# Routing on unnormed turned tokens, norm gains on gathered rows, and expert weights in half units

**Profiler page.** One profiled execution on the slowest core, in us unless ns is written; L12 is line 12 of the kernel. 1 busy time (PEld: TensorE's weight loads), 2 busy tenths in 40 slices (PEclk: granted clock), 3 DMA queues, 4 the chain that ended last, 5 costly groups with the idle time before them and its releaser, 6 DMA issues.

```text
span 2375.4 us, 30462 instructions
## 1 busy us (share of the span) xinstructions
PE 2122.1 (89%) x12990; PEld 1524.1 (64%) x12990; DVE 1107.5 (47%) x1850; ACT 731.2 (31%) x1327; POOL 58.4 (2%) x88
## 2 busy tenths in 40 slices
PE   7977999999979889999998689998999789998998
PEld 7865433333348644343342668998997678898996
DVE  4664232222245633222222457666554456666554
ACT  4741110000025311000000445543443445543442
POOL 2000000000000000000000000010000000010000
PEclk9977999999979889999999789999999889999999
DMA  8107999999964389999999422454555423454551
GB/s 303 72 36 266 428 428 427 427 428 428 428 249 142 136 345 428 427 428 427 428 428 385 169 71 103 142 184 163 178 178 177 160 71 113 152 198 157 184 178 71
DMA packets 127627, 602.36 MB, mean 254 GB/s; under 512 B 5580, under 2 KB 24144, under 8 KB 102784
## 3 DMA queue, kind: packets, MB, share of 16 engines
q1 hardware_dynamic: 122592, 589.32, 62.7%
q10 hardware_dynamic: 3920, 9.89, 1.2%
q0 software_dynamic: 976, 1.15, 0.3%
HBM read 599.29 MB, written 1.05 MB: 253 GB/s over the span
## 4 chain that ended last, share of the span: by engine, by line
PE 68%; DMA 16%; DVE 12%; ACT 3%; issue 1%; SPq 0%; ACTq 0%; DVEq 0%
PE ps L1333 12%; PE ps L423 9%; PE ps L424 9%; PE ps L425 9%; DMA rx<-in_w_up 8%; DMA ring<-in_w_up 8%; PE ps L1368 6%; DVE CL L405 2%; PE ps L436 2%; PE ps L438 2%; PE ps L437 2%; PE ps L519 2%; DVE ARm L934 2%; PE ps L2664 2%; PE ps L2666 2%; PE ps L2665 2%
## 5 line engine op out<-in xcount | busy, mean ns | idle before, releaser
L423 PE MATMUL ps<-XTH,CH 128*128 128x256 f32 x1456 | 427.3, 293 | 40.6 <-DVE CL L405 31.5
L405 DVE TENSOR_TENSOR CL<-ring,CH 128x1024 fp32r<-128x1024 f32 x284 | 333.4, 1213 | 266.1 <-ACT CH L400 266.0
L424 PE MATMUL ps<-XTL,CH 128*128 128x256 f32 x1456 | 420.2, 289 | 0.0
L425 PE MATMUL ps<-XTH,CL 128*128 128x256 f32 x1456 | 419.8, 288 | 0.0
L400 ACT ACTIVATE CH<-ring 128x1024 fp32r<-128x1024 f32 x284 | 282.9, 1045 | 119.3 <-PE ps L2666 60.7
L423 PEld LDWEIGHTS ps<-XTH,CH 128*128 128x128 f32 x1456 | 288.4, 198 | 46.4 <-DVE CL L405 33.7
L424 PEld LDWEIGHTS ps<-XTL,CH 128*128 128x128 f32 x1456 | 288.4, 198 | 0.5
L425 PEld LDWEIGHTS ps<-XTH,CL 128*128 128x128 f32 x1456 | 287.9, 198 | 0.0
L1333 PE MATMUL ps<-rx,ARM 128*64 128x512 f32 x1024 | 249.1, 610 | 30.8 <-DMA rx<-in_w_up 19.2
L1333 PE MATMUL ps<-ring,ARM 128*64 128x512 f32 x1024 | 242.6, 600 | 23.9 <-DMA ring<-in_w_up 14.5
L1349 DVE TENSOR_TENSOR ARM<-ARM,ps 128x512 f32<-128x512 f32 x32 | 22.0, 688 | 453.6 <-PE ps L1333 453.6
(11 more groups left out here) (401 smaller groups left out, 3634.8 us busy)
## 6 DMA issues: line engine op xcount, KB each, us to landing
ring<-in_w_gate SPq DMA_DIRECT2D x32, 2048.0 KB, 23.5
ring<-in_w_up SPq DMA_DIRECT2D x32, 2048.0 KB, 26.8
rx<-in_w_down SPq DMA_DIRECT2D x32, 2048.0 KB, 27.1
rx<-in_w_gate SPq DMA_DIRECT2D x32, 2048.0 KB, 26.3
ring<-in_w_down SPq DMA_DIRECT2D x32, 2048.0 KB, 27.1
rx<-in_w_up SPq DMA_DIRECT2D x32, 2048.0 KB, 26.6
ring<-in_w_ffn SPq DMA_DIRECT2D x30, 2048.0 KB, 8.0
ring<-in_w_in SPq DMA_DIRECT2D x14, 2048.0 KB, 8.8
```

Of the source, the lines that this page charges most:

```text
L405: v.e.tensor_tensor(pc.lo[:, cs], pc.ap[:, cs], pc.hi[:, cs].bitcast(F), ALU.subtract).then_inc(dve_done, v.put("lo", pc.k))
L423: p.e.matmul(o, pc.hi[:, c, n0:n0 + 128], src[0][:, c, :], start=c == 0, stop=False)
L424: p.e.matmul(o, pc.hi[:, c, n0:n0 + 128], src[1][:, c, :], start=False, stop=False)
L425: m = p.e.matmul(o, pc.lo[:, c, n0:n0 + 128], src[0][:, c, :], start=False, stop=c == nk - 1)
```

**Timings so far.**

| what | value |
|---|---|
| median of three runs | 2375.05 us (2371.9 to 2380.11) |
| the profiled execution: its time, its span | 2377.15 us, 2375.4 us |
| TensorE matmuls busy | 2122.1 us (89%) |
| VectorE busy | 1107.5 us (47%) |
| ScalarE busy | 731.2 us (31%) |
| read from HBM | 599.29 MB, 253 GB/s over the span |
| chain that ended last, by engine | PE 68%, DMA 16%, DVE 12%, ACT 3%, issue 1% |
| largest group on it | expert gate and up products (L1333), 12% |

**Task.**

```python
y = jnp.dot(jnp.concatenate([y_mix, y_mem], axis=-1), w_o[i])
x = layer_norm(DEEPNORM_ALPHA * x + y, ln1_g[i], ln1_b[i])
f = hierarchical_moe(x, ...)                 # the part that the change is about
x = layer_norm(DEEPNORM_ALPHA * x + f, ln2_g[i], ln2_b[i])

# hierarchical_moe
g_logits = jnp.dot(t, w_rg).astype(jnp.float32) + b_rg
g_idx = jnp.argmax(g_logits, axis=-1)
e_logits = (jnp.dot(t, w_re) + b_re).reshape(n_tok, N_GROUPS, EXPERTS_PER_GROUP)
top_v, top_i = lax.top_k(e_logits[rows, g_idx], EXPERT_TOPK)
top_w = jax.nn.softmax(top_v, axis=-1) * g_w[:, None]
for g in range(N_GROUPS):
    h = silu(einsum('td,edf->tef', t, w_gate[g])) * einsum('td,edf->tef', t, w_up[g])
    out = out + einsum('tef,efd->td', h * combine[:, g, :, None], w_down[g])
```

**Modification.**

- The tokens are turned before they are normed, and the router's products take the turned raw sums; its weights are multiplied by the norm's gain once at the start (`dve_router`), and mean, scale and bias are put in afterwards. X itself is shifted and scaled on ScalarE, and its gain and bias follow in four VectorE operations behind the first gather.
- The gathered rows get gain and bias as they leave PSUM, a feature column at a time.
- The w_o products come in another order, with the turning and the logits of token tile 0 among them. The picking of groups and experts is done for all four groups at once, group and expert steps alternating; the expert weights are worked out after the first one-hot tile.
- Each 2 MB load of an expert weight becomes two of 1 MB with semaphores of their own, freed half by half. The extra slots wait only for the last w_o product.
- The last pair's down product, its sums and its return are interleaved by halves of the width, and the flag for overfull experts is read before them.

```diff
self.ap = slot.ap[:, 0:a * n].rearrange("p (a n) -> p a n", a=a)
+        self.parts = [slice(h * a // halves, (h + 1) * a // halves) for h in range(halves)]
+        self.nth = []
+        for h in range(halves):
+            slot.loads[h] += 1
+            self.nth.append(slot.loads[h])
...
+        def dve_router():
+            b = mix_area(0, 6836, 288).rearrange("p (c n) -> p c n", c=8)
+            v.wait_ge(route_in, ROUTE_IN)
+            for l in range(2):
+                w = WR[:, 288 * l:288 * l + 288].rearrange("p (c n) -> p c n", c=8)
+                v.own()
+                v.e.tensor_tensor(b, w, bc_end(GF[:, l, 1, :], 36), ALU.mult).then_inc(dve_done, v.put())
+                v.own()
+                v.e.tensor_tensor(w, w, bc_end(GF[:, l, 0, :], 36), ALU.mult).then_inc(dve_done, v.put("router", l))
+                v.e.reduce_sum(RB[:, l, 1, :], b.rearrange("p c n -> p n c"), AX.X).then_inc(dve_done, v.put())
+                v.own()
+                v.e.reduce_sum(RB[:, l, 0, :], w.rearrange("p c n -> p n c"),
+                               AX.X).then_inc(dve_done, v.put("router parts"))
...
+        WO_ORDER = [(0, 0), (0, 1), (1, 0), (1, 1), (2, 0), (3, 0), (2, 1), (3, 1)]
         def pe_out(l):
             ys = tuple(eights(t) for t in MIX[l][2])
-            for n in range(4):
+            for n, t in WO_ORDER:
                 pc = p_piece(f"mix{l}", W_O[l] + n)
-                for t in range(2):
-                    p_toks((f"wo{l}", n, t), pc, t, ys, [6, 7, 0, 1, 2, 3, 4, 5] if l == 0 else list(range(8)), f"y{l}")
+                p_toks((f"wo{l}", n, t), pc, t, ys, [6, 7, 0, 1, 2, 3, 4, 5] if l == 0 else list(range(8)), f"y{l}",
+                       between=(lambda: pe_logits(l, 0)) if (n, t) == (3, 1) else None)
+                if (n, t) == (2, 1):
+                    pe_raw(l, 0)
+            pe_raw(l, 1)
+            pe_logits(l, 1)
             p.name("end", "mix", l)
+        def pe_raw(l, t):
+            sv = X[:, t, :].rearrange("p (d c) -> p c d", c=8)
+            p.wait_ge(dve_done, v.at(f"wo{l}", 3, t))
+            for c0 in (0, 4):
+                b = take((f"xt{l}", t, c0))
+                for c in range(4):
+                    m = p.e.transpose(b[:, c * 128:c * 128 + 128], sv[:, c0 + c, :], C("ident"))
+                m.then_inc(pe_done, p.put(f"xt{l}", t, c0))
+        def pe_logits(l, t):
+            m = moes[l]
+            b = take(("logits", l, t))
+            for c in range(8):
+                if c % 4 == 0:
+                    p.wait_ge(act_done, a.at(f"xt{l}", t, c))
+                i = p.e.matmul(b[0:36, 0:128], m.wr[:, c, :], m.XT[:, c, t * 128:t * 128 + 128], start=c == 0, stop=c == 7)
+            i.then_inc(pe_done, p.put("logits", l, t))
         def act_out(l):
...
+        def act_raw(l, t):
+            m, s = moes[l], small(f"sd{t}", 1)
+            x = X[:, t, :]
+            for c0 in (0, 4):
+                a_plain(turned_part(m.XT, t, c0), tile(f"xt{l}", t, c0).rearrange("p (c t) -> p c t", c=4), f"xt{l}", t, c0)
+                if c0 == 0:
+                    a_layer_norm(f"ln1 {l}", t)
+            a_plain(m.LT[0:36, t * 128:t * 128 + 128], tile("logits", l, t)[0:36, 0:128], "logits", l, t)
+            a.wait_ge(dve_done, v.at("shift", l, t))
+            a.e.activation(x, x, ACT.Identity, bias=small(f"shift{t}", 1), scale=s).then_inc(act_done, a.put())
+            a.own()
+            a.e.activation(m.X[0][:, t, :], x, ACT.Copy).then_inc(act_done, a.put("x halves", l, t))
...
+        def dve_variance(l, t):
+            st = small("stats", 48).rearrange("p (t k s) -> p t k s", t=2, k=4)
+            mv, s = small(f"mv{t}", 2), small(f"sd{t}", 1)
+            v.own()
+            v.e.bn_aggr(mv, st[:, t]).then_inc(dve_done, v.put())
+            v.own()
+            v.e.tensor_scalar(s, mv[:, 1:2], 1.0, 1e-5, ALU.mult, ALU.add).then_inc(dve_done, v.put("var", f"ln1 {l}", t))
+        def dve_shift(l, t):
+            m = moes[l]
+            mv, s, h = small(f"mv{t}", 2), small(f"sd{t}", 1), small(f"shift{t}", 1)
+            v.wait_ge(act_done, a.at("sd", f"ln1 {l}", t))
+            v.e.reciprocal(s, s).then_inc(dve_done, v.put())
+            v.own()
+            v.e.tensor_scalar(h, mv[:, 0:1], s, -1.0, ALU.mult, ALU.mult).then_inc(dve_done, v.put("shift", l, t))
+            v.own()
+            v.e.scalar_tensor_tensor(m.r.A[:, t, :], RB[:, l, 0, :], h, RB[:, l, 1, :], ALU.mult,
+                                     ALU.add).then_inc(dve_done, v.put())
+        def dve_lower(l, t):
+            m = moes[l]
+            v.wait_ge(act_done, a.at("x halves", l, t))
+            v.e.tensor_tensor(m.X[1][:, t, :], X[:, t, :], m.X[0][:, t, :].bitcast(F),
+                              ALU.subtract).then_inc(dve_done, v.put("x halves", l, t))
         def pool_out(l):
...
+            b = take(("router sums", l))
+            for t in range(2):
+                p.wait_ge(act_done, a.at("logits", l, t))
+                i = p.e.transpose(b[:, t * 36:t * 36 + 36], m.LT[0:36, t * 128:t * 128 + 128], C("ident")[0:36, 0:36])
+            i.then_inc(pe_done, p.put("router sums", l))
             b = take(("places", l))
             p.wait_ge(dve_done, v.at("sel", l))
+            p.e.matmul(b[:, 0:64], C("before"), m.r.sel.rearrange("p t e -> p (t e)"), start=True, stop=False)
+            p.e.matmul(b[:, 32:64], C("ones"), m.r.sel[:, 0, :], start=False, stop=True).then_inc(pe_done, p.put("places", l))
+            b = take(("totals", l))
+            for t in range(2):
+                i = p.e.matmul(b[:, 0:32], C("ones"), m.r.sel[:, t, :], start=t == 0, stop=t == 1)
+            i.then_inc(pe_done, p.put("totals", l))
...
+            dve_lower(l, 1)
+            v.wait_ge(pe_done, p.at("places", l))
+            v.e.scalar_tensor_tensor(r.pos, tile("places", l)[:, 0:64].rearrange("p (t e) -> p t e", t=2), 1.0, r.sel,
+                                     ALU.add, ALU.mult).then_inc(dve_done, v.put("places", l))
...
         def dve_gather(l, q):
             m = moes[l]
             for c in (0, 4):
-                v_plain(m.XG[:, c:c + 2, :], tile("xg", l, q, c).rearrange("p (k s) -> p k s", k=2), "xg", l, q, c)
+                b = tile("xg", l, q, c).rearrange("p (k s) -> p k s", k=2)
+                v.wait_ge(pe_done, p.at("xg", l, q, c))
+                for k in range(2):
+                    v.e.tensor_scalar(m.XG[:, c + k, :], b[:, k, :], GF[:, l, 0, c + k:c + k + 1],
+                                      GF[:, l, 1, c + k:c + k + 1], ALU.mult, ALU.add).then_inc(dve_done, v.put("xg", l, q, c))
         def dve_places(l, q):
...
+                        landed(p, us[x], c // 4)
                         i = p.e.matmul(b[64 * x:64 * x + 64, :], m.XG[:, c, s0 + 64 * x:s0 + 64 * x + 64],
                                        us[x].ap[:, c, :], start=c == 0, stop=c == 7)
+                    if c == 3:
+                        i.then_inc(pe_done, p.put("moe", l, pair, k, 0))
...
+        def pe_down(l, pair, between=None):
             m = moes[l]
             us = m.units[pair][2]
             for n, i in ((0, B_Y0), (1, B_Y1)):
                 b = take(("down", l, pair, n), i)
                 p.wait_ge(dve_done, v.at("turn", l, pair))
                 for c in range(4):
+                    if between and (n, c) == (1, 3):
+                        between()
                     for x in range(2):
-                        p.wait_ge(us[x].slot.landed, 16 * us[x].nth)
+                        landed(p, us[x], c // 2)
                         i = p.e.matmul(b[64 * x:64 * x + 64, :], m.HT[:, c, 64 * x:64 * x + 64],
                                        us[x].ap[:, c, n * 512:n * 512 + 512], start=c == 0, stop=c == 3)
+                    if (n, c) == (1, 1):
+                        i.then_inc(pe_done, p.put("moe", l, pair, 2, 0))
...
-                pe_down(l, pair)
-            pe_back(l, 15, 0)
+                pe_down(l, pair, (lambda: pe_back(l, 15, 0)) if pair == 15 else None)
             pe_back(l, 15, 1)
-            pe_over(l)
+            pe_over(l, some)
...
+            dve_weights(l)
+            dve_hot_weights(l, 0)
...
+            v.wait_ge(gb_in, 32 * (2 * l + 1))
+            for k, op in ((0, ALU.mult), (1, ALU.add)):
+                for t in range(2):
+                    v.own(1 if k else 0)
+                    v.e.tensor_tensor(X[:, t, :], X[:, t, :], GB[:, k, :], op).then_inc(dve_done, v.put("tokens", l))
...
+            some = over_flag(v, l)
+            for n in range(2):
+                dve_down(l, 15, (n,))
+                dve_back(l, 15, n)
...
             for u in loads:
-                if u.before:
-                    engine, key = u.before.freed
-                    if engine:
-                        y.wait_ge(dve_done, v.at(*key))
-                    else:
-                        y.wait_ge(pe_done, p.at(*key))
-                elif u.after is not None:
```

(171 more changed lines are left out.)

163 lines of the change are left out of this document (63 added, 100 removed).

**Outcome.** Run time stayed within half a per cent, down by 0.34%.

The changed kernel takes 2366.82 us (median of ten runs, 2365.34 to 2370.46), the kernel before beside it 2375.13 us; the ratio is 0.9966, with a 95% interval from 0.9954 to 0.9978. That is 8 us gained where 38 us were forecast, outside the predicted range of 2320 to 2354 us.

What follows compares the result with a forecast made beforehand. Weight loads were taken to bound the expert stages; 13 us at the stream's start, 4 and 3 at the end give 20 us a layer, 40 in all, against 1 to 3 us of added cost: 2337 us, range 2320 to 2354.

Steps and rivals of the forecast that it cites:

- 40 us forecast for the two layers: Both expert layers: 20 us saved in each, from an earlier stream start and a shorter layer end.
- the layers' ends: From the last up load to the layer's end: down product some 4 us sooner, sums and flag about 3 us more.
- Weight loads bound the expert stages.: Expert stages: DMA engines fully busy at 427 GB/s from 300 to 500 us, so weight loads set the time.
- The stream starts about 13 us earlier in each layer.: Front of each expert layer: shorter path to the first expert product and earlier freeing start the continuous stream 13 us sooner.
- The credit of 2.5 us for half a unit: First slot refill: half units free their first megabyte after half a product, worth one megabyte, 2.5 us.
- The premise that all eight slots are filled before the first expert product: Stream start: all slots already full, so the continuous stream starts only when the first product frees one, at 226.93 us.
- The 88 units left take about 432 us at 427 GB/s, whatever TensorE does.: Continuous weight stream: the remaining units of 2.097 MB take about 432 us at 427 GB/s, independent of TensorE.
- the strongest way to the other side: Weight streams: 1 MB loads less efficient, rate 6% lower, costing about 55 us and ending at 2390 us; slower given 0.02.
- The down product ends some 4 us sooner, interleaved sums and the early flag give 3 more.: End of each layer: down product ends with its own load, some 4 us sooner; sums and flag about 3 us more.
- the last half: Layer's end: with halves TensorE has only this part left when a load lands, so down ends some 4 us sooner.

**Why the prediction was wrong.**

The changed kernel is 0.34% faster than the one before (8 us), and not 1.6%. The main cause: each expert weight is now loaded in two loads of 1 MB, and with them the stream of weights that bounds both expert stages runs at 421 GB/s instead of 427. That costs 7 to 8 us in each layer. With whole loads of 2 MB put back into the changed kernel the rate was 427 GB/s again, the 87 weights from the first refill on took 430.9 and 429.9 us instead of 437.9 and 438.0, and the kernel took 2360.0 us instead of 2366.8; with the half loads alone put into the kernel before the rate was 421 GB/s and it took 2383.2 us, 0.31% slower than before. This is the largest part of the shortfall and not all of it: of 40 us forecast for the two layers 9 came. The slower rate took 15, a megabyte moved into the stream 5.5, a queue at the start of the first layer's stream 2.5, and the layers' ends gave 5.6 us where 14 had been forecast. With whole loads and the megabyte moved out again the kernel was 0.76% faster than before (2359.0 us), still less than half of the forecast.

Step by step, with the profiled executions of before and after:

- "Weight loads bound the expert stages." This held. With the gather's operand laid out without a stride TensorE had 16 us less to do between 330 and 640 us, and the kernel took 2366.4 us, which can't be told from the changed kernel's 2366.8. (The chain of the kernel before goes through an up load in every second of the late pairs, at 387.9, 445.2, 505.4, 564.2 and 622.9 us, and not in each, as the prediction has it.)
- "The stream starts about 13 us earlier in each layer." The first refill is issued at 213.9 us instead of 226.9 in the first layer; in the second it is 18.0 us earlier, of which 5.0 come from the first layer. So 13.0 and 12.9 us. The first expert product came at 210.2 us, against an estimate of 209. The credit of 2.5 us for half a unit (a unit is one expert weight of 2 MB) freed early is an average of two unlike layers: against whole loads, and counted from the first expert product, the first refilled unit landed 0.7 us earlier in the first layer and 3.9 us in the second. The premise that all eight slots are filled before the first expert product did not hold in the first layer: the eighth load landed at 223.0 us before, 3.2 us into the product, and at 218.5 us after, 4.6 us behind the first refill's issue, so that the refill stood in the queue.
- "The 88 units left take about 432 us at 427 GB/s, whatever TensorE does." This is the step that failed. TensorE did not matter, but the rate was taken from a trace whose loads were twice as long. The prediction named a lower rate only as the strongest way to the other side, at 6%, and put none of it into the sum. The measured loss was 1.4%, and even that cost 7.0 us in the first layer and 8.1 in the second, by what whole loads gave back.
- The same step left out that the stream gets longer. Gain and bias of the second norm, 1 MB, were loaded at 193 us before, ahead of the stream, and are now behind pair 4, inside it: an estimate of 2.5 us a layer, 1 MB at 421 GB/s. With that load moved behind the stream the 87 weights from the first refilled one on took 2.6 and 1.2 us less and the kernel 2362.0 us; moved in addition to whole loads, it took 2.9 and 2.6 us off the stream, which then ran its 87 weights in 428.0 and 427.3 us, as before the change.
- From the first refill's issue to the last landing the changed kernel lost 12.3 and 10.3 us. The rate makes about 15 of these 22.6 us, the added megabyte 5.5, and the queue behind the extra slots 2.5 (first layer only), which accounts for them within about half a microsecond.
- "The down product ends some 4 us sooner, interleaved sums and the early flag give 3 more." This step failed too. From the stream's last landing to the next stage 4.3 and 1.3 us were gained, 3 a layer and not 7. The last down product was bound by the up product in front of it and not by its own load: in the first layer before it began at 665.4 us, 2.1 us after its load had landed. The gain is all ahead of it. The up product takes the two experts' chunks in turn, so it can begin when the third of four loads lands, with 2.5 us of its loads left, and 2.6 us earlier against the stream's end than before; but it then takes 7.1 us, so TensorE is not down to "the last half". What the two layers show apart is mostly TensorE's clock: the 30 matmuls of the last up product took 8.8 us in the first layer before and in the second layer after, with a granted clock of 0.78 and 0.79 in these stretches, and 7.1 us in the other two with 1.00. TensorE had waited for the load before all four. The interleaved sums and the early flag, forecast at 3 us, gave next to nothing: from the end of the up product to the next stage it was 32.6 us before and 32.5 after in the first layer, 36.8 and 36.5 in the second. One reason shows in the trace: on VectorE the sums of the first half run ahead of the lower half of the second, whose ScalarE part is ready at 669.9 us but is taken up at 670.8.

The chain after, first layer, shows that row of VectorE operations.

```profile
667.75 0.70 DVE X L1531
668.47 0.70 DVE SM L487
669.27 0.70 DVE X L1531
669.99 0.71 DVE SM L487
670.79 0.76 DVE YLe L1507
```

The sum that comes out: 25.9 us of head start, less 22.6 given back by the stream, plus 5.6 at the ends is 8.9 us, and the traces show 9.0 at the start of the stage behind the second expert layer (1315.8 against 1324.8 us). The profiled span differs by 11.9 us, the medians of ten runs by 8.3. The rest of the span, which the change left as it was, took between 1047.7 and 1052.2 us in seven traces (all but the one with loads of 64 partitions), so differences of this size there say nothing of the change.

How the shorter loads cost rate is argued from packet times only. A 16 KB packet took 616 ns; of the 8 KB packets that replace it two take 628 ns, 12 ns more. Eight such pairs to a DMA engine and weight make 0.095 us, somewhat over the 0.076 measured in the steady part (39.76 us for eight weights instead of 39.15). The one completion write more, at 10 ns, is short against that, unless it holds up what stands behind it. Over the whole kernel the queue of the weights moved the same bytes in more packets and with more engine time: 62.7% of 2375.4 us is 1489 us before, 63.9% of 2363.5 us is 1510 us after, 1.4% more (packets, MB, share; the first line is before).

```profile
q1 hardware_dynamic: 122592, 589.32, 62.7%
q1 hardware_dynamic: 150240, 589.33, 63.9%
```

The Trainium skill, DMA: Bandwidth & Descriptors, section "Why small descriptors are slow (HBM only)", names a fixed overhead of about three cycles a packet. The trace points the same way, with 12 ns for the second packet, but no run shows what these 12 ns consist of. No run separated packets from completions: loading each weight in two loads of 64 partitions each, meant for that, ran at 223 GB/s and took 3212.5 us.

**What to carry to other kernels.**

In a stage whose transfers never pause, a head start survives only if the bytes and the rate of the stream stay as they were: price each cut of a load as a slope over the whole stage, and each load that is moved into it at its own bytes, before counting what the cut frees at its ends. Here cutting 2 MB loads in two cost 7 to 8 us of stream a layer against 1 to 4 us at its front and 1 to 3 at its end, and was a loss by itself. A product that starts earlier on half a load gains only if it, and not the product ahead of it, was waiting for the load. Work on an engine that waits for the stream (37 us of slower gather products a layer) cost nothing that could be measured.

**What the runs showed of the hardware.**

- Loads cut by partition are slow here even when both halves are issued back to back: 128 partitions a load gave 427 GB/s, 64 gave 223, with the DMA engines busy all the time and a 16 KB packet at 1,190 instead of 616 ns. The Trainium skill, SBUF — State Buffer, section "Door 1: The DMA port swizzle", says that partitions 0 to 63 reach only 8 of 16 ports, with about 218 GB/s as the limit; the trace comes out near it, at 223.
- Cutting each load along the free dimension, at 128 partitions, cost 1.4% of the rate (421 against 427 GB/s), and that with the queue never empty.
- A stationary operand of float32 with elements 32 bytes apart takes 338 ns to load, against 191 ns for a contiguous one (granted clock 0.98 and 0.99 in these stretches), and its matmuls of 256 columns take longer with it (mean 408 ns a matmul against 294 over the first layer). With the operand made contiguous again the load took 191 ns.
